# Column strips for the query sums of squares, and a later place for the exponentials, in a four-layer transformer kernel

## The chip, the cores and the metric

One core of a Trainium2 chip runs the whole program. The metric is device time in microseconds (us) for one execution, the median of several. TensorE (PE; its weight loads are shown as PEld) multiplies, VectorE (DVE) and ScalarE (ACT) work element by element, GpSimd (POOL) and SyncE (SP) issue most of the transfers. Each engine takes its instructions strictly in the order in which the program lists them; semaphores tie the engines together.

## The reference, cut to what matters

`x` has 256 tokens and 2048 features, in fp32. Two layers mix a Fourier branch with latent attention of 8 heads, then an even layer (a pooling branch, and attention of 16 heads with a top-k mask), then an odd layer (windowed attention of 32 heads with sinks). The two attention cores before which queries are normalised are

```python
q = rms_norm(dq.reshape(B, T, DSA_HEADS, DSA_HEAD_DIM), q_gain)        # even: 16 heads of 64
q = rms_norm(q.reshape(B, T, SWA_Q_HEADS, SWA_HEAD_DIM), q_gain)       # odd: 32 heads of 64
p = jax.nn.softmax(logits, axis=-1)                                    # each attention, each head
```

`rms_norm` divides by the root of the mean square over the 64 features of one head and one token. The kernel leaves the queries as they are and multiplies the logits by that factor, so it needs the factor with tokens on the partitions: one column for each head and token half.

## The kernel before, in words

**The weight stream.** Nearly all the work is products of activations with weights that are read once from HBM. A weight tile is 512 KB, two blocks of 128 rows by 512 columns. Each is split in two fp32r halves: ACT copies the upper half (`whi`, the `split` step), DVE subtracts it from the tile for the lower half (`wlo`, L2192), and PE makes three products of each block (`mm`, L1496 on). There are 9 landing buffers (`stg`) and 4 buffers for `whi`; splits run three tiles ahead of the products (`AHEAD`).

**The order.** `Plan` writes one list of steps before the program is built; every engine goes through it and takes what is its own. `run` (L175) emits for each tile the load, the split of that tile, the product of the tile three before it, and then calls `round` twice. Attention, pooling and norms are Python generators; a round lets each active one (six at most, `WINDOW`) go on to its next `yield`. So one `yield` is half a tile, and what a generator emits in a round stands on each engine behind the steps of older generators of that round and ahead of the next tile's split. A fragment of PE's small work stands between the products of two tiles.

**Query sums of squares** (`head_rinv`, L799): once in the even layer with 8 blocks of 128 features (two heads each), four times in the odd layer with 4 blocks. It takes one of the four small PSUM banks (`banks`, PB) at its start and keeps it until `rinv_in`. For each block: ACT squares it (`qsq`, L2049), and PE multiplies it by the two columns of `BLK`, which hold ones on one half of the partitions each (`qsum`, L1812: for each token half the squares are the stationary operand and `BLK` the moving one, two columns). Two buffers for squares alternate. Then DVE reads all 4nb columns (`rinv_in`, L2481), makes the inverse root (`rinv_y`) and scales it (`rinv`). A block takes three rounds, two more for the first in the odd layer.

```python
            a = self.tick("qsq")
            self.step("qsq", buf=i, bfree=ifree, src=qbase + k * S, q=qtoks["q", k])
            yield
            yield
            mm = self.tick("qsum")
            self.step("qsum", bank=b, free=fr, k=k, nb=nb, buf=i, a=a)
```

**Softmax.** In the even and odd layers `softmax_heads` (L748) takes a pair of heads: PE `sm_mm` (logits into two banks), one round later DVE `sm_max` (L2435: scale, bias, row maximum), which frees the banks, one round later ACT `sm_exp` (L2032), then DVE `sm_prob` (L2468), four rounds later (six for every fourth pair in the odd layer) PE `smt_mm` (transposes, L1795), ACT `smt` (copy from PSUM), two rounds later PE `sv_mm` and ACT `sv`. The pair waits for `rinv` at its start. In the two latent layers `heads` (L693) emits `score_max` (DVE) and `exp` (ACT, L2017) of each head of the pair in one round; there the banks are freed by `exp`.

**What closes a stretch.** `gate_post` (L452) needs the attention's blocks of `z` and would run rounds without tiles between them (`drain`) if they were not there yet; in the plan before, none of these drains runs a round. POOL issues the bias tables of the odd layer behind the last even `sm_logit` (`toep_windowed`) and the norm's rows behind the last `score_mm` (`ln_load`).

Of the kernel before, what the change touches and what calls it, by code (L numbers as in the profile page):

```python
# [12 lines left out]
ALU = mybir.AluOpType  # L13
ACT = mybir.ActivationFunctionType
# [3 lines left out]
S = 256  # L18
KT = D // 128
EPS = 1e-6  # L20
# [41 lines left out]
class Plan:  # L62
# [475 lines left out]
    def mla(self, l):  # L538
# [154 lines left out]
        def heads(h):  # L693
# [8 lines left out]
            ss = [None, None]  # L702
            for n, b in enumerate((b0, b1)):
                m, nm = self.small(2), self.small(2)
                ss[n] = self.small(2)
                nmx = self.tick("score_max")
                self.step("score_max", bank=b, mm=mm, m=m, nm=nm)
                P[n], ifree = bufs[n]
                ex[n] = self.tick("exp")
                self.step("exp", bank=b, buf=P[n], bfree=ifree, nm=nm, nmx=nmx, ss=ss[n])  # L710
                self.banks.put(b, ex[n])
            yield
            for n in range(2):
# [34 lines left out]
    def softmax_heads(self, kind, h, Tk, qtok, ktok, ttok, rq, mask, zb):  # L748
# [4 lines left out]
        mm = self.tick("sm_mm")  # L753
# [43 lines left out]
        self.z[zb] = a  # L797

    def head_rinv(self, nb, qbase, qtoks, v, out):  # L799
        b, fr = yield from self.take(self.banks)  # L800
        mm = None
        for k in range(nb):
            while not self.sqbuf.free or ("q", k) not in qtoks:
                yield
            i, ifree = self.sqbuf.get()
            a = self.tick("qsq")
            self.step("qsq", buf=i, bfree=ifree, src=qbase + k * S, q=qtoks["q", k])
            yield
            yield
            if nb == 4 and k == 0:  # L810
                yield
                yield
            mm = self.tick("qsum")
            self.step("qsum", bank=b, free=fr, k=k, nb=nb, buf=i, a=a)
            self.sqbuf.put(i, mm)
            yield
        n = 4 * nb
        a = self.tick("rinv_in")
        self.step("rinv_in", bank=b, n=n, v=v, mm=mm)
        self.banks.put(b, a)  # L820
# [418 lines left out]
def build(nc, A):  # L1239
    with ExitStack() as ctx:  # L1240
        def sb(name, shape, dt=F32):
            return ctx.enter_context(nc.sbuf_tensor(name, shape, dt))
# [1 line left out]
        plan = Plan().whole()  # L1244
        names = sorted(plan.count)
        names += ["x_landed", "c_landed", "const_landed", "later_landed", "brw_landed", "rows_landed", "pos_landed", "rel_landed",
                  "scr_landed", "out_landed", "out_last", "c_mm", "c_tanh", "c_act", "ca", "cz", "set_mm", "rope_arg", "rope_tab", "neg_sink",
                  "bias_mm", "ve", "ae"]
        SEM.clear()
        for n in names:  # L1250
            SEM[n] = ctx.enter_context(nc.semaphore(n))
# [42 lines left out]
        SNK = sb("SNK", [128, 32])  # L1294
        NSN = sb("NSN", [128, 32])
        SS2 = sb("SS2", [128, 8])
        PM = [ctx.enter_context(nc.psum_tensor(f"PM{i}", [128, 512], F32)) for i in range(4)]
        PB = [ctx.enter_context(nc.psum_tensor(f"PB{i}", [128, 512], F32)) for i in range(4)]
        PM += PB[2:4]
# [7 lines left out]
        def ar(o, n):  # L1307
            return AR[:, o:o + n]
# [175 lines left out]
        def tensor(e):  # L1484
# [4 lines left out]
            def mm(out, l, r, start, stop):  # L1489
                return e.matmul(out, l, r, start=start, stop=stop, skip_group_check=True)  # L1490

            for kind, s in plan.order:
# [318 lines left out]
                    ins.then_inc(SEM["sv_mm"], 1)  # L1811
                elif kind == "qsum":  # L1812
                    q.wait_ge(s["a"])
                    q.wait_ge(const)
                    q.wait_all(s["free"])
                    k, nb = s["k"], s["nb"]
# [51 lines left out]
        def scalar(e):  # L1868
# [4 lines left out]
            def act(out, x, f=ACT.Copy, **k):  # L1873
                return e.activation(out, x, f, **k)  # L1874

            for kind, s in plan.order:
# [172 lines left out]
                elif kind == "qsq":  # L2049
                    q.wait_ge(s["q"])  # L2050
                    q.wait_all(s["bfree"])
                    act(ar(SQ2 + s["buf"] * 512, S), ar(s["src"], S), ACT.Square).then_inc(SEM["qsq"], 1)
# [41 lines left out]
        def vector(e):  # L2094
# [88 lines left out]
            for kind, s in plan.order:  # L2183
# [42 lines left out]
                elif kind == "bias":  # L2226
                    q.wait_ge(("bias_mm", 1))
                    e.tensor_copy(BCL[:, :], B[:, 0:96]).then_inc(SEM["bias"], 1)
                elif kind == "gains":
                    q.wait_ge(("set_mm", 1))  # L2230
                    e.tensor_copy(VEC[:, 0:NV], B[:, 0:NV]).then_inc(SEM["vec"], 1)
                    q.wait_ge(("rel_landed", 32))
# [246 lines left out]
                            ins = e.tensor_scalar(L[:, o:o + n], L[:, o:o + n], ri[:, 2 * i + t:2 * i + t + 1], None, ALU.mult)  # L2479
                        ins.then_inc(SEM["sm_prob"], 1)  # L2480
                elif kind == "rinv_in":  # L2481
                    n, v = s["n"], s["v"]
                    q.wait_ge(s["mm"])
                    e.tensor_scalar(RIW[:, v:v + n], B[:, 0:n], 1.0 / 64, EPS, ALU.mult, ALU.add).then_inc(SEM["rinv_in"], 1)
# [201 lines left out]
```

## Time and profile before

| | us |
|---|---|
| median of 3 runs | 1574.26 (1571.62 to 1576.31) |
| the profiled execution's own time | 1573.62 |
| its span, first to last instruction | 1571.8 |
| PE busy | 1498.9 (95%), 10159 matmul instructions |
| PE weight loads busy | 1327.6 (84%) |
| DVE busy, ACT busy | 1064.3 (68%), 704.6 (45%) |
| mean granted TensorE clock | 0.989 |

A busy PE is not a PE at its peak, since the ends of matmuls are modelled; the steps from the start of one matmul to the start of the next tell what an instruction costs. An fp32 matmul stands in the rows as two instructions, a transpose as one. The stages, by the first and last rows of their lines: first latent layer up to some 440 us, second to 805, even to 1205, odd to the end. Softmax work of the even layer lies between 990 and 1066 us, that of the odd layer between 1290 and 1441.

### The profile page before, as it was taken

How to read it: one execution, taken by the hardware profiler on the slowest of the kernel's cores; microseconds unless marked ns; L12 is line 12 of the kernel's file. 1: busy time of each engine (PE TensorE's matmuls, PEld its weight loads, DVE VectorE, ACT ScalarE, POOL GpSimd, SP SyncE). 2: the span in 40 equal slices, each digit the busy share in tenths (PEclk: the TensorE clock that was granted, in tenths of full speed). 3: DMA queues.
4: the chain of work that ended last, by engine and by line, in shares of the span. 5: the costliest groups of instructions: out<-in, count | busy, mean ns of one | idle time of the engine just before them, and what ended most of it. 6: DMA issues, size and time to landing. Idle time of an engine off the chain costs nothing.

```text
span 1571.8 us, 25518 instructions
## 1 busy us (share of the span) xinstructions
PE 1498.9 (95%) x10159; PEld 1327.6 (84%) x10159; DVE 1064.3 (68%) x1729; ACT 704.6 (45%) x1212; POOL 45.3 (3%) x66
## 2 busy tenths in 40 slices
PE   5999999999979999999979999999998999999999
PEld 3678789987869788998859998889987998888987
DVE  3348688899987667577575673785645657766653
ACT  1334234334445445444345444554444546655442
POOL 3000000000000000000000000010000000000000
PEclk9999999999989999999989999999999999999999
DMA  9998888998837566776645554456665553434673
GB/s 355 406 407 306 290 301 322 350 362 330 331 107 257 195 197 200 254 253 201 216 157 189 151 171 147 144 187 191 188 191 158 157 158 121 124 116 135 186 219 102
DMA packets 102126, 347.15 MB, mean 221 GB/s; under 512 B 11392, under 2 KB 21876, under 8 KB 101240
## 3 DMA queue, kind: packets, MB, share of 16 engines
q1 hardware_dynamic: 96888, 327.42, 61.6%
q0 software_dynamic: 5120, 18.11, 3.5%
q8 instruction: 80, 1.31, 0.3%
q14 instruction: 38, 0.31, 0.1%
HBM read 343.27 MB, written 2.21 MB: 220 GB/s over the span
## 4 chain that ended last, share of the span: by engine, by line
PE 73%; DVE 12%; DMA 6%; ACT 5%; issue 3%; SPq 1%; DVEq 0%; ACTq 0%
PE PM L1490 61%; PE PB L1490 7%; DMA stg<-in_w_in 5%; DVE wlo L2192 2%; ACT whi L1874 2%; ACT AR L1874 1%; DMA stg<-in_w_ada 1%; DVE AC L2105 1%; PE PB L1725 1%; DVE X L2105 1%; SPq L1390 1%; PE PB L1697 1%; DVE SM L2455 1%; PE PB L1800 1%; DVE SM L2105 1%
## 5 line engine op out<-in xcount | busy, mean ns | idle before, releaser
L2192 DVE TENSOR_TENSOR wlo<-stg,whi 128x1024 fp32r<-128x1024 f32 (+2 forms) x417 | 497.9, 1204 | 344.6 <-ACT whi L1874 342.5
L1874 ACT ACTIVATE whi<-stg 128x1024 fp32r<-128x1024 f32 (+2 forms) x417 | 429.5, 1038 | 440.5 <-PE PM L1490 334.5
L1490 PE MATMUL PM<-Hh,whi 128*128 128x256 f32 x1824 | 528.2, 292 | 13.6 <-DVE wlo L2192 9.6
L1490 PE MATMUL PM<-Hh,wlo 128*128 128x256 f32 x1776 | 500.5, 285 | 0.0
L1490 PE MATMUL PM<-Hl,whi 128*128 128x256 f32 x1824 | 496.6, 284 | 0.0
L1490 PEld LDWEIGHTS PM<-Hh,whi 128*128 128x128 f32 x1824 | 352.1, 193 | 32.7 <-issue 16.8
L1490 PEld LDWEIGHTS PM<-Hh,wlo 128*128 128x128 f32 x1776 | 343.3, 193 | 0.0
L1490 PEld LDWEIGHTS PM<-Hl,whi 128*128 128x128 f32 x1824 | 341.5, 192 | 0.6
L1490 PE MATMUL PM<-whi,Hh 128*128 128x512 f32 (+1 forms) x576 | 223.6, 389 | 0.6 <-DVE wlo L2192 0.5
L1490 PE MATMUL PM<-wlo,Hh 128*128 128x512 f32 (+1 forms) x576 | 220.2, 384 | 0.0
L1490 PE MATMUL PM<-whi,Hl 128*128 128x512 f32 (+1 forms) x576 | 218.3, 384 | 0.0
L2105 DVE SCALAR_TENSOR_TENSOR AC<-stg,CA,AC 128x1024 f32<-128x1024 f32 x120 | 153.6, 1280 | 8.2 <-DMA stg<-in_w_ada 5.7
L1490 PEld LDWEIGHTS PM<-whi,Hh 128*128 128x128 f32 x576 | 108.5, 188 | 23.0 <-DVE wlo L2192 1.4
L1490 PEld LDWEIGHTS PM<-wlo,Hh 128*128 128x128 f32 x576 | 108.5, 188 | 20.9 <-issue 0.2
L1490 PEld LDWEIGHTS PM<-whi,Hl 128*128 128x128 f32 x576 | 107.1, 188 | 21.6
L1490 PE MATMUL PM<-whi,ARL 128*128 128x512 f32 (+1 forms) x272 | 86.1, 383 | 0.0
L1874 ACT ACTIVATE AR<-PB 128x384 f32<-128x384 f32 (+2 forms) x104 | 45.9, 476 | 83.6 <-PE PB L1800 26.4
L1490 PE MATMUL PB<-AR 64*128 64x256 f32 (+4 forms) x576 | 71.4, 352 | 4.4 <-ACT AR L1874 3.2
L1490 PEld LDWEIGHTS PB<-AR 64*128 64x128 f32 (+2 forms) x576 | 46.2, 170 | 21.0 <-issue 6.6
L1490 PEld LDWEIGHTS PM<-whi,ARL 128*128 128x128 f32 x272 | 51.2, 188 | 10.3 <-issue 0.4
L1490 PE MATMUL PM<-wlo,ARL 128*128 128x512 f32 (+1 forms) x144 | 54.4, 378 | 0.0
L1874 ACT ACTIVATE AR<-PM 128x256 f32<-128x256 f32 (+2 forms) x58 | 24.2, 466 | 58.2 <-PE PM L1490 58.2
(281 smaller groups left out, 1412.3 us busy)
## 6 DMA issues: line engine op xcount, KB each, us to landing
stg<-in_w_ada SPq DMA_DIRECT2D x163, 512.0 KB, 6.2
stg<-in_w_in SPq DMA_DIRECT2D x105, 512.0 KB, 5.3
stg<-in_even_w_in SPq DMA_DIRECT2D x80, 512.0 KB, 3.6
stg<-in_odd_w_in SPq DMA_DIRECT2D x72, 512.0 KB, 3.5
stg<-in_w_out SPq DMA_DIRECT2D x64, 512.0 KB, 4.3
stg<-in_even_w_out SPq DMA_DIRECT2D x32, 512.0 KB, 4.2
stg<-in_odd_w_out SPq DMA_DIRECT2D x32, 512.0 KB, 3.9
AR<-in_w_ada SPq DMA_DIRECT2D x29, 512.0 KB, 15.0
```

Source lines behind the costliest of these rows:

```text
L1390: e.dma_start(dst, src).then_inc(SEM[f"landed{slot}"], 16)
L1490: return e.matmul(out, l, r, start=start, stop=stop, skip_group_check=True)
L1697: ins = e.transpose(B[:, kk * S + t * 128:kk * S + t * 128 + 128], XN[:, t, k * 128:(k + 1) * 128], IDN[:, :])
L1725: ins = e.matmul(B[:, 0:S], ar(UU + t * 1024 + s["g"] * 128, 128), CSS[:, t, :], start=t == 0, stop=t == 1)
L1800: ins = e.transpose(B[:, n * 128:(n + 1) * 128], L[:, n * 128:(n + 1) * 128], IDN[:, :])
L1874: return e.activation(out, x, f, **k)
L2105: return e.scalar_tensor_tensor(out=out, in0=in0, scalar=scalar, in1=in1, op0=op0, op1=op1)
L2192: e.tensor_tensor(wlo[s["slot"]][:, :, 0:n], stg[s["slot"]][:, :, 0:n], whi[s["hi"]][:, :, 0:n].bitcast(F32), ALU.subtract).then_inc(SEM[" ...
L2455: a = seen(e.tensor_reduce(m, L.rearrange("p (k n) -> p k n", k=6), AX.X, ALU.max))
```

## The change

It has two parts. `head_rinv` takes four blocks at a time: four squares (two to a round) into four buffers, then four matmuls with one stationary operand, `BLK32` (`BLK` and 30 columns of zeros, 128x32), and the squares as the moving operand of 256 columns, block k into the 32 partitions from 32k of one bank; ACT copies the strip sums back to SBUF (`qsum_out`), PE transposes the two token halves into the second half of the same bank (`qsum_tr`), and DVE reads the sums from there through a pattern of strides. The bank is taken only before the matmuls. The even layer does this twice. The second part is `behind_split`: it yields once, and once more if no new split has been emitted since. In `softmax_heads` it takes the place of the yield between `sm_max` and the exponentials; in the latent `heads` it stands between the maxima of both heads, now together, and their exponentials. A memset and a copy for `BLK32` go to DVE's setup step `gains`, behind the constants.

```diff
@@ Plan
-        self.sqbuf = Free([0, 1])
+        self.sqset = Free([0])
+    def behind_split(self):
+        n = self.count["hi"]
+        yield
+        if self.count["hi"] == n:
+            yield
@@ heads (latent layers)
             for n, b in enumerate((b0, b1)):
-                m, nm = self.small(2), self.small(2)
-                ss[n] = self.small(2)
-                nmx = self.tick("score_max")
-                self.step("score_max", bank=b, mm=mm, m=m, nm=nm)
+                m, nms[n], ss[n] = self.small(2), self.small(2), self.small(2)
+                nmx[n] = self.tick("score_max")
+                self.step("score_max", bank=b, mm=mm, m=m, nm=nms[n])
+            yield from self.behind_split()
+            for n, b in enumerate((b0, b1)):
                 P[n], ifree = bufs[n]
                 ex[n] = self.tick("exp")
...
@@ softmax_heads
         self.banks.put(b1, lg[1])
-        yield
+        yield from self.behind_split()
         for n in range(2):
             ex = self.tick("sm_exp")
@@ head_rinv
-        b, fr = yield from self.take(self.banks)
-        mm = None
-        for k in range(nb):
...
+        for k0 in range(0, nb, 4):
+            while not self.sqset.free or any(("q", k) not in qtoks for k in range(k0, k0 + 4)):
                 yield
...
+            for k in range(k0, k0 + 4):
+                a = self.tick("qsq")
+                self.step("qsq", buf=k - k0, bfree=ifree, src=qbase + k * S, q=qtoks["q", k])
+                if k % 2:
+                    yield
+            yield
+            if nb == 4:
                 yield
+            b, fr = yield from self.take(self.banks)
             mm = self.tick("qsum")
...
+            c = self.tick("qsum_out")
+            self.step("qsum_out", bank=b, mm=mm)
+            yield
+            yield
+            mm = self.tick("qsum")
+            self.step("qsum_tr", bank=b, c=c)
+            self.sqset.put(0, mm)
+            yield
+            a = self.tick("rinv_in")
+            self.step("rinv_in", bank=b, nb=nb, k0=k0, v=v, mm=mm)
+            self.banks.put(b, a)
@@ tensor
-                    for t in range(2):
-                        o = t * 2 * nb + 2 * k
-                        ins = mm(B[:, o:o + 2], ar(SQ2 + s["buf"] * 512 + t * 128, 128), BLK, k == 0 and t == 0, k == nb - 1 and t == 1)
+                    for k in range(4):
+                        ins = mm(B[32 * k:32 * k + 32, 0:S], BLK32[:, :], ar(SQ2 + k * S, S), True, True)
+                elif kind == "qsum_tr":
+                    q.wait_ge(s["c"])
                     for t in range(2):
+                        ins = e.transpose(B[:, S + t * 128:S + t * 128 + 128], ar(SQ2 + t * 128, 128), IDN[:, :])
@@ scalar
+                elif kind == "qsum_out":
+                    q.wait_ge(s["mm"])
+                    act(ar(SQ2, S), B[:, 0:S]).then_inc(SEM["qsum_out"], 1)
@@ vector, gains
+                    q.wait_ge(const)
+                    a = seen(e.memset(BLK32[:, :], 0.0))
+                    q.wait_ge(a)
+                    e.tensor_copy(BLK32[:, 0:2], BLK).then_inc(SEM["blk32"], 1)
```

## Rows read from the trace of the kernel before

**Rows 1.** The page, part 4: the chain that ended last, by engine.
```profile
PE 73%; DVE 12%; DMA 6%; ACT 5%; issue 3%; SPq 1%; DVEq 0%; ACTq 0%
```

**Rows 2.** Odd softmax stretch: length, PE, PEld, DVE, ACT, POOL busy; clock, DMA, GB/s.
```profile
1290.00:1441.00 151.00, 145.66 (x1220) 131.14 (x1218) 112.67 (x286) 94.88 (x264) 0.00 (x0) 1.00 0.40 120
```

**Rows 3.** Waits of PE's weight loads, 588 to 660 us: total us, times, longest.
```profile
PEld PB L1490 <- ACT AR L1874: 0.7, 1, 0.7
```

**Rows 4.** The same view, 940 to 1066 us (even layer).
```profile
PEld PB L1490 <- ACT AR L1874: 2.2, 4, 0.9
...
PEld PB L1800 <- DVE RX L2479: 0.9, 3, 0.4
...
PEld PB L1800 <- DVE AR L2479: 0.4, 2, 0.2
```

**Rows 5.** The same view, 1290 to 1441 us (odd layer).
```profile
PEld PB L1490 <- ACT AR L1874: 2.5, 7, 0.7
PEld PB L1800 <- DVE AR L2479: 2.2, 2, 1.9
PEld PB L1490 <- DVE RIW L2484: 0.9, 1, 0.9
...
PEld PM L1490 <- DVE wlo L2192: 0.7, 2, 0.3
```

**Rows 6.** PE in order of time around one qsum: start us, busy us, instruction.
```profile
1297.46 0.28 PE L1490 MATMUL PM<-Hh,wlo 128*128 128x256 f32 x1
1297.58 0.50 PE L1490 MATMUL PB<-IB,AR 128*128 128x2 f32 x4
...
1298.15 0.28 PE L1490 MATMUL PM<-Hl,whi 128*128 128x256 f32 x1
```

**Rows 7.** PE in order of time around four strip matmuls of the gate rows.
```profile
759.50 0.39 PE L1490 MATMUL PM<-wlo,Hh 128*128 128x512 f32 x1
759.73 0.39 PE L1490 MATMUL PM<-whi,Hl 128*128 128x512 f32 x1
760.05 0.64 PE L1490 MATMUL PB<-AC,ONE 128*32 128x256 f32 x8
...
760.95 0.39 PE L1490 MATMUL PM<-wlo,ARL 128*128 128x512 f32 x1
```

**Rows 8.** PE in order of time around six transposes of a head pair.
```profile
1431.93 0.82 PE L1800 MATMUL PB<-IDN,AR 128*128 128x128 f32 x6
...
1432.70 0.28 PE L1490 MATMUL PM<-Hl,whi 128*128 128x256 f32 x1
```

**Rows 9.** PE in order of time, four starts after a wait.
```profile
967.19 0.70 PE L1490 MATMUL PB<-AR,AC 128*128 128x256 f32 x2 [0.83 <-ACT AC L1874]
...
1302.06 0.71 PE L1490 MATMUL PB<-AR 64*128 64x128 f32 x6 [0.34 <-ACT AR L1874]
...
1320.18 0.61 PE L1490 MATMUL PB<-IB,AR 128*128 128x2 f32 x4 [0.51 <-ACT AR L1874]
...
1417.93 0.90 PE L1800 MATMUL PB<-IDN,AR 128*128 128x128 f32 x5 [1.71 <-DVE AR L2479]
```

**Rows 10.** ACT in order of time: the first exponential of two pairs, the split behind them.
```profile
1408.54 0.40 ACT L1874 ACTIVATE RX<-RX,SM 128x128 f32<-128x128 f32 x1 [6.00 <-DVE SM L2105]
...
1413.38 1.04 ACT L1874 ACTIVATE whi<-stg 128x1024 fp32r<-128x1024 f32 x1
```

**Rows 11.** DVE in order of time: the last maximum and the wlo behind it.
```profile
1411.03 0.16 DVE L2105 SCALAR_TENSOR_TENSOR SM<-SM,NSN 128x4 f32<-128x4 f32 x1
1414.45 1.23 DVE L2192 TENSOR_TENSOR wlo<-stg,whi 128x1024 fp32r<-128x1024 f32 x1 [3.25 <-ACT whi L1874]
```

**Rows 12.** Instructions by line and form: ACT copies from PSUM; count, busy us, mean ns.
```profile
L1874 ACT ACTIVATE AR<-PB 128x256 f32<-128x256 f32 x30 | 11.0, 384 | 30.7 <-PE PB L1738 10.6 <-PE PB L1725 10.2 <-PE PB L1490 9.7
```

**Rows 13.** The chain in order of time: 32-column strips, then fp32 at full width.
```profile
80.43 1.86 PE PB L1490 x32
...
196.88 2.59 PE PM L1490 x12
```

More of the change, by code:

```diff
@@ L701, in heads @@
             P, D, ex = [None, None], [None, None], [None, None]
-            ss = [None, None]
+            ss, nms, nmx = [None, None], [None, None], [None, None]
             for n, b in enumerate((b0, b1)):
-                m, nm = self.small(2), self.small(2)
-                ss[n] = self.small(2)
-                nmx = self.tick("score_max")
-                self.step("score_max", bank=b, mm=mm, m=m, nm=nm)
+                m, nms[n], ss[n] = self.small(2), self.small(2), self.small(2)
[3 more added lines that the diff above has]
+            for n, b in enumerate((b0, b1)):
                 P[n], ifree = bufs[n]
                 ex[n] = self.tick("exp")
-                self.step("exp", bank=b, buf=P[n], bfree=ifree, nm=nm, nmx=nmx, ss=ss[n])
+                self.step("exp", bank=b, buf=P[n], bfree=ifree, nm=nms[n], nmx=nmx[n], ss=ss[n])
                 self.banks.put(b, ex[n])
@@ L799, in head_rinv @@
     def head_rinv(self, nb, qbase, qtoks, v, out):
-        b, fr = yield from self.take(self.banks)
-        mm = None
-        for k in range(nb):
-            while not self.sqbuf.free or ("q", k) not in qtoks:
+        for k0 in range(0, nb, 4):
+            while not self.sqset.free or any(("q", k) not in qtoks for k in range(k0, k0 + 4)):
                 yield
-            i, ifree = self.sqbuf.get()
-            a = self.tick("qsq")
-            self.step("qsq", buf=i, bfree=ifree, src=qbase + k * S, q=qtoks["q", k])
+            _, ifree = self.sqset.get()
+            ifree = ifree + (("kn_sum", self.count["kn_sum"]),)
+            for k in range(k0, k0 + 4):
[8 more added lines that the diff above has]
+            mm = self.tick("qsum")
+            self.step("qsum", bank=b, free=fr, a=a)
+            yield
+            c = self.tick("qsum_out")
+            self.step("qsum_out", bank=b, mm=mm)
             yield
             yield
-            if nb == 4 and k == 0:
-                yield
-                yield
             mm = self.tick("qsum")
-            self.step("qsum", bank=b, free=fr, k=k, nb=nb, buf=i, a=a)
-            self.sqbuf.put(i, mm)
+            self.step("qsum_tr", bank=b, c=c)
+            self.sqset.put(0, mm)
             yield
+            a = self.tick("rinv_in")
+            self.step("rinv_in", bank=b, nb=nb, k0=k0, v=v, mm=mm)
+            self.banks.put(b, a)
         n = 4 * nb
-        a = self.tick("rinv_in")
-        self.step("rinv_in", bank=b, n=n, v=v, mm=mm)
-        self.banks.put(b, a)
         yield
@@ L1246, in build @@
         names += ["x_landed", "c_landed", "const_landed", "later_landed", "brw_landed", "rows_landed", "pos_landed", "rel_landed",
-                  "scr_landed", "out_landed", "out_last", "c_mm", "c_tanh", "c_act", "ca", "cz", "set_mm", "rope_arg", "rope_tab", "neg_sink",
-                  "bias_mm", "ve", "ae"]
+                  "scr_landed", "out_landed", "out_last", "c_mm", "c_tanh", "ca", "cz", "set_mm", "rope_arg", "rope_tab", "neg_sink",
+                  "bias_mm", "blk32", "ve"]
         SEM.clear()
@@ L1296, in build @@
         SS2 = sb("SS2", [128, 8])
+        BLK32 = sb("BLK32", [128, 32])
         PM = [ctx.enter_context(nc.psum_tensor(f"PM{i}", [128, 512], F32)) for i in range(4)]
@@ L1813, in tensor @@
                     q.wait_ge(s["a"])
-                    q.wait_ge(const)
+                    q.wait_ge(("blk32", 1))
                     q.wait_all(s["free"])
-                    k, nb = s["k"], s["nb"]
+                    for k in range(4):
+                        ins = mm(B[32 * k:32 * k + 32, 0:S], BLK32[:, :], ar(SQ2 + k * S, S), True, True)
+                    ins.then_inc(SEM["qsum"], 1)
+                elif kind == "qsum_tr":
+                    q.wait_ge(s["c"])
                     for t in range(2):
-                        o = t * 2 * nb + 2 * k
-                        ins = mm(B[:, o:o + 2], ar(SQ2 + s["buf"] * 512 + t * 128, 128), BLK, k == 0 and t == 0, k == nb - 1 and t == 1)
+                        ins = e.transpose(B[:, S + t * 128:S + t * 128 + 128], ar(SQ2 + t * 128, 128), IDN[:, :])
                     ins.then_inc(SEM["qsum"], 1)
@@ L2051, in scalar @@
                     q.wait_all(s["bfree"])
-                    act(ar(SQ2 + s["buf"] * 512, S), ar(s["src"], S), ACT.Square).then_inc(SEM["qsq"], 1)
+                    act(ar(SQ2 + s["buf"] * S, S), ar(s["src"], S), ACT.Square).then_inc(SEM["qsq"], 1)
+                elif kind == "qsum_out":
+                    q.wait_ge(s["mm"])
+                    act(ar(SQ2, S), B[:, 0:S]).then_inc(SEM["qsum_out"], 1)
                 elif kind == "iq_out":
@@ L2481, in vector @@
                 elif kind == "rinv_in":
-                    n, v = s["n"], s["v"]
+                    nb, v = s["nb"], s["v"] + 2 * s["k0"]
                     q.wait_ge(s["mm"])
-                    e.tensor_scalar(RIW[:, v:v + n], B[:, 0:n], 1.0 / 64, EPS, ALU.mult, ALU.add).then_inc(SEM["rinv_in"], 1)
+                    out, total = RIW[:, v:v + 1], B[:, S:S + 1]
+                    out = bass.AP(out.tensor, out.offset, [list(out.ap[0]), [2 * nb, 2], [2, 4], [1, 2]])
+                    total = bass.AP(total.tensor, total.offset, [list(total.ap[0]), [128, 2], [32, 4], [1, 2]])
+                    e.tensor_scalar(out, total, 1.0 / 64, EPS, ALU.mult, ALU.add).then_inc(SEM["rinv_in"], 1)
                 elif kind == "rinv_y":
```

## The prediction

> **What bounds the kernel now.** I read the chain that ended last first: 73% of the span is PE [rows 1]. Then busy time by stretch: in the odd layer's softmax stretch PE is busy for 145.66 of 151 us at the full clock, DVE for 112.67 and ACT for 94.88 [rows 2]. So there, and in the even layer, a microsecond that PE no longer needs or waits comes off the end, nearly one for one. Then the waits of PE's weight loads that name a releaser. In the second latent layer's attention there is one of 0.7 [rows 3]. In the even stretch the larger ones make 2.2 + 0.9 + 0.4, and a pooling product waits 0.83 more [rows 4, 9]; in the odd one 2.5 + 2.2 + 0.9 + 0.7 [rows 5]. That is 10.6 us in all, and only 0.7 of it is a weight tile whose split is late. So the splits are not what PE lacks; PE waits for softmax steps, and a gain has to come from those or from fewer cycles.
>
> **Part A, sums of squares on PE.** Before: 24 blocks (8 even, 16 odd). A plain 256-column product starts 0.12 after the one before it; from the qsum's start to the second plain start behind it are 1298.15 - 1297.58 = 0.57, less one plain step 0.12, so a block costs PE 0.45 [rows 6]. 24 x 0.45 = 10.8. One block of the even layer stands right ahead of a pooling product that waits 0.83 for ACT anyway [rows 9]; taking it away only lengthens that wait, so 10.35 count.
>
> After: six groups of four strips and two transposes. The strip form is not new: the gate rows use four fp32 matmuls, 128x32 stationary and 256 columns moving. From the plain start at 759.73 to the second plain start behind are 1.22, less two plain steps of 0.23: 0.76 [rows 7]. Six transposes cost 1432.70 - 1431.93 - 0.12 = 0.65, so two cost 0.22 [rows 8]. 6 x (0.76 + 0.22) = 5.9. **A is 10.35 - 5.9 = -4.5 us.** Bounds: 4.9 if the hidden block counts; and if the strips ran one after the other, eight instructions at 2.59 / 12 = 0.216 in place of 0.058 [rows 13] would make a group 1.27 dearer (8 x 0.158), 7.6 in all, and A a loss of 3.1. I take the strip price, since form and operands are the same.
>
> The strips change the array's tiling and back: of the 0.76, the streaming is 8 x 0.058 = 0.46, so the two changes cost 0.30 [rows 7, 13]. The Trainium skill, page "TensorEngine Tiling (Array Packing)", section "Key Properties", says that a change of tiling mode drains TensorE, which speaks against twelve more changes; it gives no figure, the trace agrees in kind, and without that cost A would be -6.3.
>
> **Part B, the exponentials.** Round by round, `behind_split` moves `sm_exp` only where `sm_max` stands in a tile's first round; in the other half of the cases the old yield already ended behind the next split. Moved are heads 4, 12 in the even layer (with 6, which shares a round with 4), and in the odd layer 4 to 11 and 20 to 27, eight pairs of 16. What that is worth shows at heads 24 to 27. ACT sat idle for 6.00 until the first maximum was there, did the exponentials of both pairs, and began the next tile's split at 1413.38 [rows 10]. DVE had finished its maxima at 1411.19 and idled 3.25 for that split before its wlo, with `sm_prob` queued behind it [rows 11]; PE then waited 1.71 for `sm_prob` at the transposes [rows 9]. With the split ahead, ACT does it inside the 6.00, wlo follows the maxima at once, `sm_prob` runs some three us sooner, and the transposes come one round later as well. The odd layer's 2.2 on L2479 comes from moved pairs (24 to 27, 8 to 11) [rows 5]; of the even layer's 0.9 + 0.4 I give half, since its first wave is not moved [rows 4]. **B is -2.2 - 0.65 = -2.85.** In the latent layers the exponentials move by one or two rounds and banks stay held so long, but PE has a single wait of 0.7 there [rows 3], and it comes before the maxima: I cost the move at 0. The cover is that the attention's last `av` stands 12 tiles ahead of the gate that needs it in both layers (in the plan's list); without it a drain would expose the chain.
>
> **Part C, waits of the old form.** Two odd qsums wait 0.51 each for a square that stands behind exponentials on ACT (one is in [rows 9], the other 75 us later is like it), and a pair's logits wait 0.9 for the bank that `rinv_in` holds [rows 5]. In the new order all squares stand three rounds ahead of the strips, and the bank is taken late. **C is -1.9.** Some waits of 0.34 for a transposed tile's bank [rows 9] may go too, as a fourth bank is free; I count none.
>
> **What is added.** `qsum_tr` waits for ACT's copy, six times; the copy takes 0.384 [rows 12] on an ACT that is busy for 63% of the odd stretch. It is emitted one round behind the strips and the transposes two rounds later, a tile and a half; queued ahead of it may be a pair's exponentials, and queued behind the waiting PE are the next weight tile's products. Its cost lies between 0 and the 0.9 of the longest such wait on ACT [rows 4]; I take the nearest, a PE-ACT-PE round trip, 0.34 [rows 9]: **+2.0**. `rinv_in` once more for the even layer, the squares in twos, and DVE's two setup instructions: 0, behind a DVE that waits for splits (3.25, [rows 11]) or transfers. The inverse roots come five tiles sooner in the even layer and three in the odd, so the softmax starts sooner; its work per tile stays. No load changes its place; POOL's tables wait for the same last logits, now earlier. Where the sooner start lets old waits fall elsewhere, I count nothing, and widen the range.
>
> **The sum.** -4.5 - 2.85 - 1.9 + 2.0 = -7.2 against the profiled execution's own 1573.62 (span 1571.8 and 1.8 around it): 1566.4. The median of the runs is 0.64 above that execution, so the forecast is **1567.0**.
>
> **The rivals.**
> - **Only A comes.** The waits of B and C turn up at other steps, as the softmax is dealt anew over the tiles: 1574.26 - 4.5 + 2.0 = 1571.8. For it: 5.9 of the 10.6 us of waits belong to nothing that is changed. Against: the chain of heads 24 to 27 is just what the move breaks. Chance 0.20.
> - **More goes than I count.** With a fourth bank free and an earlier start, half of those 5.9 goes, and ACT's copy is always in time: 1574.26 - 4.9 - 4.75 - 2.9 = 1561.7. Chance 0.11.
> - **The strips are dearer than what they replace.** If the strips run one after the other, A is +3.1 and the rest stays: 1574.26 + 3.1 - 2.75 = 1574.6. Against it [rows 13]. Or the old products were nearly free to PE, and A a loss: with the old price at a quarter of the 0.45, 2.7 in place of 10.8, A is +3.2 and the time 1574.7. Against it [rows 6], where each block shows its 0.45. The Trainium skill's "TensorEngine Tiling (Array Packing)", section "Instruction Overhead", says that a matmul of one column takes as long as one of 60, some 60 cycles; by that, an estimate from the page, 96 instructions of 25 ns are 2.4 us. The trace does not agree. Chance of both 0.05.
> - **Slower: PE stands at `qsum_tr`.** ACT's copy gets in behind exponentials that themselves wait for `sm_max`: 6.00 idle and 4.84 of work until the next split [rows 10] is 10.8, against a lead of a tile and a half, 36 steps of 0.12, 4.3 [rows 6]. Beyond that lead PE stalls, 6.5 each time; three of the odd layer's four groups have another group's heads running: 1567.0 + 3 x (6.5 - 0.34) = 1585.5. It decides when the copy is late by more than 4.3. Against it: in the new order strips come 2.5 tiles behind the query's copy, where only one pair's maxima are under way. Chance 0.07.
> - That the change does nothing because no exponential moves is excluded by the rounds; A would stay.
>
> **How the numbers follow.** A measurement of this kernel tells 0.3% (4.7 us) from no change. Forecast 0.57 and more-than-counted 0.11 are faster: 0.68. A alone and dear strips are within 0.3%: 0.25. Slower: 0.07. The range goes from the 1561.7 of the second rival, 1561.5, past A alone to A with no gain in B and C and copies late by 0.62 each (between 0.34 and 0.9): 1574.26 - 4.5 + 3.7 = 1573.5. Left out are the strips' rival and the slower one.
>
> **What would show it.** The products with IB fall from 108 to 12 instructions; 48 strip and 12 transpose instructions stand in six places, 0.98 of PE each. L1800's waits for DVE's `sm_prob` fall by some 2.8, the waits on RIW go, and the splits on ACT stand ahead of moved exponentials. A wait of PE at `qsum_tr` beyond 0.34 would prove the addition wrong; strip starts 0.2 apart would prove A wrong; waits of the two stretches that stay at 10 us would prove B and C wrong.

## The result, and the profile after

The changed kernel takes 1557.64 us (median of 4 runs, 1556.26 to 1560.31); the kernel before, beside it, 1572.94. The ratio is 0.9901 with a 95% interval of 0.9887 to 0.9915, so 15.3 us less, where 7.2 were forecast; the time lies outside the range given. A second measurement (below) gave 0.9915 (0.9901 to 0.9929), 13.4 us less.

The page of the changed kernel: its span, the busy times, and the chain that ended last by engine, which answers to [rows 1].

```profile
span 1554.4 us, 25460 instructions
...
PE 1486.9 (96%) x10123; PEld 1316.1 (85%) x10123; DVE 1065.7 (69%) x1732; ACT 706.8 (45%) x1218; POOL 45.3 (3%) x66
...
PE 78%; DVE 11%; issue 4%; DMA 4%; ACT 3%; SPq 0%; DVEq 0%; ACTq 0%
```

The products of AR with IB fall from 108 instructions to 12, and 48 strip and 12 transpose instructions take their place, as forecast. PE's share of the chain rose from 73% to 78%: of a shorter span, more is PE's own work. To see where the gain lies, both traces are cut at the same products. All kernels here list the same 8112 products of the weight stream in the same order, so the n-th one can be found in each trace. For the odd layer these are PE's rows of products 6000 and 7718, first in the kernel before, then in the changed one:

```profile
1204.46 0.39 PE L1490 MATMUL PM<-whi,Hl 128*128 128x512 f32 x1
...
1480.02 0.28 PE L1490 MATMUL PM<-Hl,whi 128*128 128x256 f32 x1
```

```profile
1195.02 0.39 PE L1506 MATMUL PM<-whi,Hl 128*128 128x512 f32 x1
...
1462.60 0.28 PE L1506 MATMUL PM<-Hl,whi 128*128 128x256 f32 x1
```

Between them lie 275.56 us before and 267.58 after: the odd layer gained 7.98. Cut so, the other stretches are (us gained; a stretch is named by its times in the kernel before):

| kernel | 0-150 | 150-440 | 440-600 | even, 940-1100 | odd, 1204-1480 |
|---|---|---|---|---|---|
| changed | 2.41 | 4.04 | 0.00 | 2.95 | 7.98 |
| changed, second execution | 0.16 | 1.89 | -1.58 | 2.92 | 7.99 |
| before, second execution | 1.64 | 0.75 | 0.03 | -0.01 | -1.15 |

The other stretches differ by at most 0.1. The even and the odd layer come out the same in both executions of the changed kernel: 10.9 us, against 7.2 in the forecast. The rest lies in the first latent layer and ahead of it, where the kernel before, run again, differs from itself by 0.8 to 1.6 us as well. So the first question for the runs is what of the first 440 us belongs to the change, and the second why the two later layers gave 3.7 more than the sum.

The waits of PE's weight loads over the odd softmax stretch of the changed kernel, for [rows 5] (total, times, longest):

```profile
PEld PB L1506 <- ACT AR L1893: 2.2, 7, 0.8
PEld PB L1816 <- issue: 1.6, 4, 0.9
PEld PB L1506 <- DVE RX L2127: 1.2, 2, 1.1
...
PEld PB L1838 <- issue: 0.2, 1, 0.2
```

A row of the same view of the kernel before, which [rows 5] leaves out:

```profile
PEld PB L1800 <- issue: 0.7, 4, 0.2
```

The 2.2 for DVE's `sm_prob` and the 0.9 for RIW are gone. At the same transposes (L1800 before, L1816 now), however, the wait that names no releaser has grown from 0.7 to 1.6, and the wait for maxima (RX) from 0.7 to 1.2. L1838 is `qsum_tr`: of the 2.0 that I had put there for ACT's copy, there is a single 0.2, and that one without a releaser.

How much of the gain is work of PE and how much is standing, by windows between the same products (times, length, PE busy first, as in [rows 2]): even layer before and after, odd layer before and after.

```profile
940.00:1099.98 159.98, 157.18 (x1104) 140.75 (x1103) 101.42 (x180) 78.77 (x157) 4.91 (x6) 1.00 0.54 167
933.52:1090.54 157.02, 154.56 (x1092) 137.47 (x1091) 101.64 (x181) 79.29 (x159) 4.91 (x6) 1.00 0.56 170
1204.46:1480.02 275.56, 264.71 (x2187) 249.21 (x2186) 185.15 (x416) 152.46 (x341) 0.00 (x0) 0.99 0.46 139
1195.02:1462.60 267.58, 259.15 (x2163) 243.37 (x2162) 185.60 (x416) 154.09 (x345) 0.00 (x0) 0.99 0.49 143
```

PE's busy time falls by 2.62 and 5.56, together 8.2, where part A counted 4.5. Its standing (length less busy time) falls by 0.34 and 2.42, together 2.76, where B, C and the wait for the copy counted 2.75. Since the ends of matmuls are modelled, a part of a short wait counts as busy, so this split is good to some half a microsecond; the weight loads' waits that name a releaser fall by 2.3 over the same windows, from 16.3 to 14.0.

The price of the strips, in PE's order of time: four strips and what stands around them, two transposes among 512-column products, and the pooling product of [rows 9] that waited 0.83.

```profile
1261.58 0.28 PE L1506 MATMUL PM<-Hh,wlo 128*128 128x256 f32 x1
1261.79 0.64 PE L1506 MATMUL PB<-AR,BLK 128*32 128x256 f32 x8
...
1262.58 0.28 PE L1506 MATMUL PM<-Hl,whi 128*128 128x256 f32 x1
...
947.04 0.39 PE L1506 MATMUL PM<-whi,Hl 128*128 128x512 f32 x1
947.27 0.38 PE L1838 MATMUL PB<-IDN,AR 128*128 128x128 f32 x2
...
947.72 0.40 PE L1506 MATMUL PM<-wlo,Hh 128*128 128x512 f32 x1
...
960.79 2.88 PE L1506 MATMUL PB<-AR,AC 128*128 128x256 f32 x16 [1.18 <-ACT AC L1893]
```

1262.58 - 1261.58 is 1.00, less two plain steps of 0.12: 0.76, the figure taken from [rows 7]. The transposes: 947.72 - 947.04 is 0.68, less two steps of 0.23: 0.22, as from [rows 8]. The pooling product now waits 1.18, so the block ahead of it was hidden, as counted. The prices of part A hold where a fragment stands alone.

### The profile page after: what moved, and what is told of

It reads as the page before. It is cut to its first block, busy times and chain, and to the rows that moved or that the text cites. A ratio compares the mean times of both kernels' runs of the same rounds, so it can differ in the third digit from the quotient of the medians.

```text
span 1554.4 us, 25460 instructions
## 1 busy us (share of the span) xinstructions
PE 1486.9 (96%) x10123; PEld 1316.1 (85%) x10123; DVE 1065.7 (69%) x1732; ACT 706.8 (45%) x1218; POOL 45.3 (3%) x66
## 4 chain that ended last, share of the span: by engine, by line
PE 78%; DVE 11%; issue 4%; DMA 4%; ACT 3%; SPq 0%; DVEq 0%; ACTq 0%
PE PM L1506 66%; PE PB L1506 8%; DVE wlo L2214 2%; DMA stg<-in_w_in 2%; DVE AC L2127 2%; ACT whi L1893 1%; DVE X L2127 1%; DMA stg<-in_w_ada 1%; ACT AR L1893 1%; PE PB L1741 1%; PE PB L1713 1%; PE PB L1816 1%; DVE SM L2127 0%; PE PB L1788 0%; ACT Hh L1893 0%
```

## The experiments

Each kernel's median is compared with the kernel before on the same chip. The stretches are from its profiled execution, cut as above.

**The kernel before again.** No edit.

> The kernel before once more, for a second profile. The changed kernel is ahead by 2.4 us at 150 us, where nothing of the change has run but a memset and a copy, and by 6.4 at 375. Chance theory: this second profile differs from the first by one to six us over the first 375 us too, and TensorE's half-clock stretch, at 141 to 148 us in the first profile, lies elsewhere. Edit theory: the first 375 us pass as in the first profile, within 0.5 us, with the half clock at the same place.

Measured: 1572.38 in one run. It is 1.64 ahead at 150 us and 2.39 at 440, and loses 1.15 in the odd layer, where the clock shows half speed for 3.4 us from 1415.8 on; the next kernel, whose odd layer is that of the kernel before, differs there by 0.01. So the chance theory holds for the first 150 us: over all executions of this study that stretch comes out near 0 or near 2, whatever the edit, and 440 to 600 at 0 or at -1.6. For 150 to 440 one execution decides nothing; the next runs do.

**One part at a time.** The exponentials of the latent layers alone:

```
                 self.step("score_max", bank=b, mm=mm, m=m, nm=nms[n])
+            yield from self.behind_split()
+            for n, b in enumerate((b0, b1)):
                 P[n], ifree = bufs[n]
                 ex[n] = self.tick("exp")
```

> The kernel before with one edit: the exponentials of the two latent layers behind the split. Edit theory: they are where some 4 us of the unexplained gain comes from (the changed kernel gains 4.0 between 150 and 375 us), so 1569, and nothing from 375 us on. Chance theory: no gain, 1573, within 1 us.

The exponentials of the even and odd layers alone:

```
         self.banks.put(b1, lg[1])
-        yield
+        yield from self.behind_split()
```

> The kernel before with one edit: the exponentials of the even and the odd layer behind the split. My sum gave them 2.85 us: 1570. If the odd layer's surplus over the forecast (8.0 against 6.0) and the even one's (3.0 against 1.2) belong to this move, it gains 2.85 + 3.8 = 6.6: 1566. If they need the early inverse roots of the new sums of squares, 1570 or above.

The changed kernel with both of these taken back, which leaves the strips alone:

```
-            yield from self.behind_split()
-            for n, b in enumerate((b0, b1)):
                 P[n], ifree = bufs[n]
...
-        yield from self.behind_split()
+        yield
```

> The changed kernel with all exponentials put back where they stood, so the sums of squares in column strips alone. My sum: -4.5 of products, -1.9 of waits, +2.0 for the wait on the copy = -4.4: 1568.5. If the surplus of the even and odd layers comes from the earlier roots and the fourth bank, -8.2: 1564.7. If the parts only work together, less than 4.4.

| kernel | median, us | ratio (95%) | 150-440 | even | odd |
|---|---|---|---|---|---|
| latent exponentials alone | 1572.15 | 0.9982 (0.9973-0.9992) | 1.80 | -0.01 | 0.01 |
| even and odd exponentials alone | 1569.26 | 0.9970 (0.9959-0.9981) | 0.79 | 0.50 | 2.75 |
| strips alone | 1578.32 | 1.0026 (1.0015-1.0038) | -0.98 | 0.34 | -4.74 |

The second row is what part B said, 0.5 + 2.75 = 3.25 against 2.85, and its PE waits 0.5 for `sm_prob` where it waited 2.2 [rows 5]; the wait on RIW is gone there too. The third falls under "the parts only work together", but that it would be a loss I had not expected: the strips alone are slower, and by the very mechanism of the slower rival. In the strips alone, the wait of the weight loads at `qsum_tr` (here L1836) over the odd stretch is the largest of all:

```profile
PEld PB L1836 <- ACT AR L1891: 7.6, 2, 3.8
```

ACT in order of time, ahead of one of the two:

```profile
1307.83 0.40 ACT L1891 ACTIVATE AR<-AR,SM 128x128 f32<-128x128 f32 x1 [5.04 <-DVE SM L2125]
...
1309.97 0.36 ACT L1891 ACTIVATE AR<-PB 128x256 f32<-128x256 f32 x1
1310.23 1.04 ACT L1891 ACTIVATE whi<-stg 128x1024 fp32r<-128x1024 f32 x1
```

PE in order of time:

```profile
1310.38 0.69 PE L1836 MATMUL PB<-IDN,AR 128*128 128x128 f32 x2 [3.60 <-ACT AR L1891]
...
1311.30 0.41 PE L1504 MATMUL PM<-Hh,wlo 128*128 128x256 f32 x1
1311.51 0.41 PE L1504 MATMUL PM<-Hh,whi 128*128 128x256 f32 x1
```

And a window around it (length, busy times as in [rows 2], then clock, DMA share, GB/s):

```profile
1306.00:1316.50 10.50, 6.90 (x37) 6.70 (x36) 6.57 (x21) 4.67 (x14) 0.00 (x0) 0.67 0.17 50
```

ACT stands 5.04 for a maximum, does a pair's exponentials (1307.83 to 1309.97), and only then the copy that the transposes wait for. PE stands 3.6, and its next products are 0.21 apart in place of 0.12: the granted clock, 0.67 on the mean of the window, is at its lower level, 1.2 GHz. It happens at two of the odd layer's four groups. In the changed kernel the same pair's exponentials stand behind the split, and so behind the copy; ACT there:

```profile
1293.29 0.38 ACT L1893 ACTIVATE AR<-PB 128x256 f32<-128x256 f32 x1 [1.17 <-PE PB L1506]
1293.57 1.05 ACT L1893 ACTIVATE whi<-stg 128x1024 fp32r<-128x1024 f32 x1
...
1294.78 0.40 ACT L1893 ACTIVATE AR<-AR,SM 128x128 f32<-128x128 f32 x1
```

**Is the copy's place all of it?** Two kernels, both the strips alone. In the first the transposes stand a tile later, in the second the copy is emitted right behind the strips:

```
             self.step("qsum_out", bank=b, mm=mm)
             yield
             yield
+            yield
+            yield
```

> The strips alone, with the transposes of the strip sums (and all behind them) one tile later. Copy theory: the strips alone lost because PE stood twice for 3.8 us at these transposes and then ran 10.2 us at half the clock, 5.1 lost, in all 12.7; with the copy in time that is back, 1578.3 - 12.7 = 1565.6, and no half clock in the odd stretch. Rival: the strips or the earlier start lose by themselves; then the 3.8 turn up at other waits and the time stays over 1574.

```
             self.step("qsum", bank=b, free=fr, a=a)
-            yield
             c = self.tick("qsum_out")
             self.step("qsum_out", bank=b, mm=mm)
             yield
             yield
+            yield
```

> The strips alone (all exponentials where they stood before the change), with ACT's copy of the strip sums emitted one round sooner, right behind the strips and so ahead of the exponentials; nothing else moves, the transposes stand in the same round. In the odd layer the strips alone stood at -4.7 us, with 7.5 of waits for this copy and 10.2 at half the clock behind them (5.1 lost). Queue theory: the copy's place behind the exponentials is all of it, so the odd layer goes to -4.7 + 7.5 + 5.1 = +7.9 and the time to 1565. Split theory: exponentials ahead of the next split hold up the softmax anyway, so that PE waits at other steps once it no longer stands at the copy (as with the transposes one tile later, where the odd layer stayed at -1.5): the odd layer under +4, the time over 1569.

| kernel | median, us | ratio (95%) | 150-440 | even | odd |
|---|---|---|---|---|---|
| strips alone, transposes a tile later | 1573.50 | 1.0006 (0.9997-1.0015) | -0.49 | 0.93 | -1.49 |
| strips alone, copy sooner | 1569.24 | 0.9973 (0.9960-0.9986) | -1.10 | 0.35 | 4.47 |

The late transposes failed my expectation of 1565.6, and came nearer to its rival (over 1574): no wait is left at them, but all behind them comes later too, PE waits for `sm_prob` instead, and the clock falls again at 1408.5. The wait row of that kernel over the odd stretch:

```profile
PEld PB L1816 <- DVE AR L2505: 4.7, 2, 3.5
```

Of the kernel with the sooner copy: the copy on ACT in order of time, the window at the same place as above, and its wait row for `sm_prob`:

```profile
1302.40 0.38 ACT L1891 ACTIVATE AR<-PB 128x256 f32<-128x256 f32 x1
```

```profile
1306.00:1316.50 10.50, 10.16 (x90) 9.08 (x88) 6.72 (x24) 8.18 (x20) 0.00 (x0) 1.00 0.52 150
```

```profile
PEld PB L1814 <- DVE AR L2503: 1.7, 2, 0.9
```

With the copy ahead of the exponentials nothing but its place has changed, and the odd layer goes from -4.74 to +4.47. That is between the two theories, and nearer to the second (under +4, over 1569): the wait and the half clock are gone, but of the 12.6 expected back 3.4 did not come, and 1.7 of waits stand at `sm_prob`, where the changed kernel has none that names it. So the strips with the copy in time are worth 0.35 + 4.47 = 4.8 by themselves. With the 3.25 of the exponentials alone that is 8.1; the changed kernel gains 10.9, so 2.8 comes only with both.

**The latent exponentials, the bank, and the start**, each taken out of the changed kernel. The first takes the latent layers' move back (the upper half of the diff of the strips alone); the second takes the bank ahead of the squares; the third holds the roots back:

> The changed kernel without the move in the two latent layers. Alone, that move gained 2.8 us (interval 1.3 to 4.3). If it is worth the same here: 1557.6 + 2.8 = 1560.4, all of it before 440 us. Chance theory (the first layer only varies from execution to execution): 1557.6, within 1.

```
+            b, fr = yield from self.take(self.banks)
             while not self.sqset.free or any(("q", k) not in qtoks for k in range(k0, k0 + 4)):
...
-            b, fr = yield from self.take(self.banks)
             mm = self.tick("qsum")
```

> The changed kernel with the PSUM bank taken before the squares, as before the change, some two tiles earlier. If the late bank is what the change gains beyond PE's work, the old waits for a bank (0.9 for RIW, 0.3 to 0.7 each for a transposed tile's bank) come back, two to four of them: 1559 to 1561. If banks are not short: 1557.6, within 1.

```
         n = 4 * nb
         yield
+        for _ in range(6 if nb == 4 else 10):
+            yield
```

> The changed kernel with the inverse roots held back to the tiles in which they stood before (3 or 4 tiles in the odd layer, 5 in the even one); bank, strips and exponentials stay. If the sooner start brings the surplus of the odd layer: some 2.8 lost, 1560.4. If the surplus comes from the freed bank and the moved exponentials: 1557.6, within 1. If the softmax now ends too late for the gate: a wait of PE behind 1424 us, over 1561.

| kernel | median, us | ratio (95%) | 150-440 | even | odd |
|---|---|---|---|---|---|
| changed, latent move taken back | 1562.28 | 0.9935 (0.9923-0.9948) | -0.31 | 2.94 | 7.98 |
| changed, bank taken early | 1562.02 | 0.9933 (0.9921-0.9946) | 2.52 | 2.95 | 6.28 |
| changed, roots at their old tiles | 1564.66 | 0.9942 (0.9930-0.9954) | 1.02 | 1.91 | 6.00 |

Without the latent move the gain is 10.2 (0.65% of 1572), and the even and odd layers give 10.92 of their own. The late bank is worth 1.7, all in the odd layer; its part of the measured difference to the changed kernel cannot be told from the first 440 us. The wait on RIW that I had expected back did not come; the weight loads ahead of small products wait 5.0 without a releaser there, in place of 2.7, so the trace does not name what cost the 1.7. The sooner roots seemed to be worth 1.0 + 2.0 = 3.0, as the start theory had it; no wait over 0.5 stands behind 1424 us, so the softmax does not end too late for the gate. The next runs tested the start theory.

**Sooner still, and later with the exponentials moved.** The changed kernel again, and two variants: the start another tile sooner, and the transposes (with the roots) a tile later, as above but with all exponentials behind the split.

> The changed kernel again, beside its two variants. By stretches: 2.96 even, 7.98 odd (the same to 0.03 in every execution), some 2.8 in the first latent layer: 13.7 below the kernel before, a ratio of 0.9913. If the first latent layer gives the whole rest of the first measurement, 15.3: 0.9901.

```
             yield
-            if nb == 4:
-                yield
             b, fr = yield from self.take(self.banks)
...
             self.step("qsum_out", bank=b, mm=mm)
             yield
-            yield
```

> The changed kernel with two waiting rounds less in the roots' way (in the odd layer one between squares and strips; in both layers one between the copy and the transposes), so that the softmax starts another tile sooner. Start theory: three to five tiles were worth 3.0, so one gives 0.7 more: 0.7 below the changed kernel, as long as the copy has landed. Copy theory: the transposes now stand half a tile sooner behind the copy, PE waits up to 0.9 for each of six, and it is slower by one to four.

> The changed kernel, with exponentials behind the split, and the strip sums' transposes one tile later (as in the strips alone with late transposes, which stood at -1.5 us in the odd layer). If the exponentials' place is what decides, nothing of that loss is seen: within 1 of the changed kernel, at most 0.7 slower for the later start. If the later transposes themselves cost, 2 or more slower.

| kernel | median, us | ratio (95%) | 150-440 | even | odd |
|---|---|---|---|---|---|
| changed, second measurement | 1559.67 | 0.9915 (0.9901-0.9929) | 1.89 | 2.92 | 7.99 |
| a tile sooner | 1565.59 | 0.9953 (0.9941-0.9966) | 2.99 | 1.13 | 4.47 |
| transposes a tile later | 1568.12 | 0.9977 (0.9966-0.9987) | 2.71 | -2.68 | 4.95 |

The changed kernel came out as expected (0.9913). Both variants are slower, so the start theory failed. For the sooner start the copy theory had "slower by one to four"; it is 1.8 + 3.5 in the two layers, of which the waits at `qsum_tr` are 1.2. For the later transposes the second branch came ("2 or more slower"): 5.6 + 3.0. Yet three to five tiles later (the roots held back) loses only 1.0 + 2.0. So an earlier start has no price of its own that these runs show; each shift deals the softmax anew over the tiles.

What a new deal changes is not only waits. In the even layer of the sooner start PE stands for 2.4 us, as in the changed kernel, and is busy for 1.9 more. Its eight pairs' products with the values (`sv_mm`, stationary 128x64) stand one by one there; in the changed kernel they stand two by two. What a place costs is seen in the rows of one pair alone (kernel before) and of two pairs side by side (changed kernel), each with the plain product ahead and the second plain one behind:

```profile
1330.08 0.28 PE L1490 MATMUL PM<-Hh,wlo 128*128 128x256 f32 x1
1330.29 0.87 PE L1490 MATMUL PB<-AR 128*64 128x256 f32 x8
...
1331.31 0.28 PE L1490 MATMUL PM<-Hl,whi 128*128 128x256 f32 x1
```

```profile
1398.74 0.28 PE L1506 MATMUL PM<-Hh,wlo 128*128 128x256 f32 x1
1398.95 1.52 PE L1506 MATMUL PB<-AR 128*64 128x256 f32 x16
...
1400.63 0.28 PE L1506 MATMUL PM<-Hl,whi 128*128 128x256 f32 x1
```

One pair costs 1.23 - 0.24 = 0.99, two side by side 1.89 - 0.24 = 1.65: 0.33 less than two places. Four times that is 1.3 of the 1.9.

In the later transposes the even layer has a wait (PE in order of time), and DVE this ahead of it:

```profile
1041.48 1.85 PE L1508 MATMUL PB<-AR 128*64 128x256 f32 x16 [4.12 <-DVE AR L2129]
```

```profile
1038.03 0.69 DVE L2129 SCALAR_TENSOR_TENSOR TMP<-TMP,PM 128x512 f32<-128x512 f32 x1 [2.61 <-ACT TMP L1895]
...
1040.69 1.39 DVE L2129 SCALAR_TENSOR_TENSOR AR<-PB,RIW,AR 128x128 f32<-128x128 f32 x4
```

A pair's product with the values waits 4.12 for a bank that DVE's maxima must free first (1040.69), and these stand on DVE behind a step that waited 2.61 itself. No such wait stands in the changed kernel. Of the placements tried, the one of the change is the best.

## The first latent layer: where ACT waits

The gain between 150 and 440 us sorts by the latent move. With it, in seven executions: 4.04, 1.89, 1.80, 2.52, 1.02, 2.99, 2.71, a mean of 2.4. Without it, in seven (the kernel before's own zero among them): 0.00, 0.75, 0.79, -0.98, -0.49, -1.10, -0.31, a mean of -0.2. TensorE's clock does not make the difference: of this stretch each execution has 3.4 or 6.8 us at the lower level, in both groups. So the move is worth 2.6 us, in line with the 2.8 of the move alone (interval 1.3 to 4.3) and the 3 us between the ratios 0.9915 and 0.9935. The waits and the window from 230 to 375 us show how. The waits of the kernel before, of the changed one without the move, and of the changed one:

```profile
ACT whi L1874 <- DMA stg<-in_w_in: 53.4, 22, 5.8
...
PEld PM L1490 <- DVE wlo L2192: 7.7, 6, 3.3
...
ACT AR L1874 <- DVE SM L2426: 7.1, 2, 4.0
...
ACT RX L1874 <- DVE SM L2426: 3.1, 1, 3.1
```

```profile
PEld PM L1504 <- DVE wlo L2212: 8.0, 5, 4.2
...
ACT RX L1891 <- DVE SM L2450: 3.1, 1, 3.1
ACT AR L1891 <- DVE SM L2450: 3.1, 1, 3.1
```

```profile
PEld PM L1506 <- DVE wlo L2214: 4.5, 2, 3.7
```

The windows of the kernel before and of the changed one:

```profile
230.00:375.00 145.00, 138.52 (x1000) 129.55 (x999) 130.02 (x147) 61.54 (x96) 2.21 (x4) 0.99 0.91 339
```

```profile
230.00:375.00 145.00, 140.92 (x1007) 131.91 (x1005) 134.97 (x152) 64.28 (x98) 2.20 (x4) 0.99 0.93 349
```

ACT stood 10.2 and 6.2 us in front of exponentials whose maxima were not there, with splits queued behind it. With the move those waits are gone, PE waits 4.5 for `wlo` in place of 7.7 to 8.0, and the transfers run at 349 GB/s in place of 339. Near 302 us PE waits 1.0 to 1.9 for `wlo` in each of the seven executions without the move, and in none of the seven with it. The splits themselves wait 53.4 us for tiles of `w_in` here, so the weights' arrival sets their pace; that a split which is done sooner gives its landing buffer back sooner, and so brings the next load forward, is argued from this and was not tried by itself. In the second latent layer the move is worth nothing (from 600 to 940 us no execution differs by over 0.1), as I had it. There ACT stands even longer for maxima, but its splits wait for no transfer; the kernel before, 588 to 733 us:

```profile
ACT whi L1874 <- PE PM L1490: 38.3, 22, 2.4
ACT AR L1874 <- DVE SM L2426: 13.3, 4, 4.1
```

## Why the forecast was too small

Point by point, against the steps of the prediction:

- **Part A**'s prices were right: 0.76 and 0.22 measured to the hundredth where they stand alone, and the hidden block ahead of the pooling product stayed hidden. The Trainium skill, page "TensorEngine Tiling (Array Packing)", section "Key Properties", says that changing the tiling mode drains the engine; the trace agrees again, with 0.30 of the 0.76 beside the streaming of 0.46.
- **Part B** was right in kind and near in size: 3.25 alone against 2.85. Of the 2.2 at `sm_prob` in the odd layer 1.7 went, and RIW's 0.9, which I had put under C, went with it.
- **Part C**: no wait for a square and none for RIW is left in the odd layer. Since RIW's 0.9 goes with the exponentials alone, B and C are not a plain sum; and the late bank is worth 1.7 there, where I had counted 0.9.
- **The step "I take the nearest, a PE-ACT-PE round trip, 0.34"** for the wait at `qsum_tr` failed. What counts is not the round trip but what stands ahead of the copy on ACT. With the exponentials behind the split nothing there waits for DVE, and the six waits are 0.2 together, not 2.0; with the exponentials ahead of it, PE stands 3.8 twice, beyond both ends of the bounds 0 and 0.9. This error is 1.8 us, and it does not show in the sum: PE's standing fell by 2.76 where 2.75 was forecast, since of the 4.75 of B and C only some 3.0 went on balance (1.6 without a releaser and 1.2 for maxima stand there now). That the two cancel is luck.
- **The step "its work per tile stays", with "where the sooner start lets old waits fall elsewhere, I count nothing",** failed, and by PE's rows it is the whole miss of the two later layers: PE's busy time fell by 8.2, and part A is 4.5 of it. The other 3.7 (1.4 in the even layer, 2.3 in the odd one) is by subtraction the softmax's own small work, which costs PE less as it is dealt now. In the odd layer 8 of the 16 pairs' products with the values stand two by two, in the kernel before none; at 0.33 for each of the four places saved, an estimate from the rows above, that is 1.3 of the 2.3. It comes mostly with the strips: alone, with the copy in time, they bring the odd layer's busy time from 264.71 to 260.04 (4.7, of which A has 3.3), with three such places. What makes the rest, in the even layer above all (two by two in both kernels), stays open. The variants show how wide this term is: their shifts cost 3.0 to 8.7 against the changed kernel. It has either sign, and 0 was no estimate of it.
- **The step "in the latent layers I cost the move at 0"** failed: 2.6. I had read PE's waits of the second latent layer [rows 3] and taken it for both. The first one differs, not in ACT's waits for maxima (10.2 there, 13.3 in the second) but in what its splits wait for: 53.4 us of transfers, with a DMA share of 0.91.

So the miss of the two later layers is 10.9 - 7.2 = 3.7, and the first layer adds 2.6: 10.9 + 2.6 = 13.5, against 13.4 in the second measurement and 15.3 (interval 13.4 to 17.8) in the first.

That the two parts need each other is the other side of it. Alone they give 3.25 and -4.4 in the later layers, together 10.9.

The slower rival was a real mechanism, but its chance was put on the wrong edit: it needs the strips without the moved exponentials. I had argued against it from the tiles between query copy and strips; what keeps it off is the other half of the same change. "More goes than I count" was nearest for the two later layers (its copies in time came true), and still had no term for the first.

## What to carry to other kernels

When a new step waits for an engine that works in order, list what stands ahead of it on that engine and whether any of that waits itself; the price is that wait, not a round trip, and here it was 0.2 or 7.6 us by the order of two lines. Count small work of PE by the places at which it stands as well as by its instructions: two pieces of the same shape side by side cost less than apart. Two parts of one change that touch the same queue are costed together, since here one alone was a loss of 4 us and with the other a gain of nearly 8 (10.9 less 3.25). A layer whose pace is set by transfers is read apart from its twin: what a late split costs there, PE's waits of the other layer do not show.

## What the runs showed of the hardware

After PE had stood 3.6 us for the copy, its granted clock was at the lower level, 1.2 GHz: 0.67 on the mean of the 10.5 us around, with products 0.21 apart in place of 0.12. The waits that are left in the changed kernel's odd stretch, up to 1.1, leave the clock at 1.00. The Trainium skill, page "TensorE: Matmul & The Clock Gate", section "What's actually happening", says that the clock of an idle TensorE goes to half; these rows agree. With the copy ahead of the exponentials the strips' odd layer is 4.47 + 4.74 = 9.2 us shorter, of which 7.6 was standing at the copy. After the 4.12 of the later transposes products were 0.21 apart as well.

Two transposes cost 0.22 and six 0.65 [rows 8], 0.11 each: between plain products they have no price for the place. Products with a stationary operand of 128x64 do, 0.33, and the strips of 128x32 have 0.30 beside their streaming.

The first 150 us take one of two lengths some 2 us apart, and 440 to 600 us one of two 1.6 apart, in executions of the same kernel; the clock's lower level lies at other places in them. A gain that a profile shows there has to be seen in several executions before it is put down to an edit.
